# A hybrid GLA / short-convolution layer on 8 cores: the two sample steps of the mixing stage reordered

**Profile.** One profiled execution on the slowest core, in us unless ns is written; L12 is line 12 of the kernel. 1 busy time (PEld: TensorE's weight loads), 2 busy tenths in 40 slices (PEclk: granted clock), 3 DMA queues, 4 the chain that ended last, 5 costly groups with the idle time before them and its releaser, 6 DMA issues.

```text
span 889.1 us, 16966 instructions; the slowest of 8 cores (872.9 to 889.1 us)
## 1 busy us (share of the span) xinstructions
PE 813.7 (92%) x6093; PEld 565.7 (64%) x6102; DVE 408.3 (46%) x863; ACT 315.9 (36%) x624; POOL 235.5 (26%) x254
## 2 busy tenths in 40 slices
PE   0267999999899999899999999999999999999995
PEld 0145888888677777656655656565656565665884
DVE  0324757658739573834323632353144515431622
ACT  1033534623635333533333442244135313521411
POOL 4422454443345443302231021112102120202001
PEclk9999999999988888889999999999999999999998
DMA  9999966283231404898892300030002001100101
GB/s 158 192 173 210 176 158 101 82 179 96 97 98 49 143 20 88 137 190 141 195 161 50 143 2 1 1 142 1 1 36 107 2 1 58 62 1 1 72 2 48
DMA packets 22594, 79.47 MB, mean 89 GB/s; under 512 B 2160, under 2 KB 13296, under 8 KB 15984
## 3 DMA queue, kind: packets, MB, share of 16 engines
q0 software_dynamic: 5328, 37.78, 26.1%
q1 hardware_dynamic: 17184, 40.60, 13.2%
HBM read 96.04 MB, written 20.12 MB: 131 GB/s over the span
## 4 chain that ended last, share of the span: by engine, by line
PE 79%; DMA 12%; issue 2%; POOL 2%; DVE 2%; ACT 2%; another core or an unknown queue 1%; DVEq 0%; POOLq 0%; ACTq 0%; SPq 0%
PE pb L528 24%; PE pb L546 22%; PE pb L286 16%; PE pb L463 7%; DMA mem<-w_in 5%; DMA mem<-w_down 4%; PE pb L327 3%; DMA x1d<-mem 2%; PE pb L426 2%; DMA mem<-x1d 1%; PE pb L316 1%; PE pb L299 1%; PE pb L556 1%; POOL mem L1256 0%
## 5 line engine op out<-in xcount | busy, mean ns | idle before, releaser
L528 PE MATMUL pb<-mem 128*128 128x384 bf16 (+1 forms) x1536 | 243.0, 320 | 0.0
L546 PE MATMUL pb<-mem 128*128 128x384 bf16 (+1 forms) x1536 | 237.6, 317 | 1.6 <-DMA mem<-w_down 1.6
L528 PEld LDWEIGHTS pb<-mem 128*128 128x128 bf16 x1536 | 151.5, 99 | 90.4 <-issue 2.5
L546 PEld LDWEIGHTS pb<-mem 128*128 128x128 bf16 x1536 | 150.1, 98 | 88.2 <-issue 2.9
L286 PE MATMUL pb<-mem 128*128 128x256 bf16 (+1 forms) x1440 | 168.0, 279 | 12.0 <-DMA mem<-w_in 10.8
L286 PEld LDWEIGHTS pb<-mem 128*128 128x128 bf16 x1440 | 139.4, 102 | 39.0 <-issue 19.4
L1120 DVE SCALAR_TENSOR_TENSOR mem<-pb,mem 128x384 bf16<-128x384 f32 (+1 forms) x192 | 102.2, 535 | 127.1 <-ACT mem L703 127.1
L703 ACT ACTIVATE mem<-pb 128x384 f32<-128x384 f32 (+1 forms) x192 | 90.1, 472 | 138.9 <-PE pb L528 90.9
L1132 DVE SCALAR_TENSOR_TENSOR mem<-pb,mem 128x384 f32<-128x384 f32 (+1 forms) x40 | 23.6, 591 | 145.2 <-PE pb L546 145.2
L710 ACT ACTIVATE mem<-mem 128x384 f32<-128x384 f32 (+1 forms) x48 | 24.2, 504 | 176.4 <-DVE mem L1132 142.4
L1346 POOL TENSOR_TENSOR mem<-mem 128x384 f32<-128x384 f32 (+1 forms) x36 | 34.3, 952 | 143.5 <-ACT mem L710 143.5
(11 more groups left out here) (130 smaller groups left out, 703.1 us busy)
## 6 DMA issues: line engine op xcount, KB each, us to landing
mem<-w_ada POOLq DMA_DIRECT2D x12, 1024.0 KB, 17.0
mem<-xpT SPq DMA_DIRECT2D x8, 1024.0 KB, 10.6
mem<-w_up POOLq DMA_DIRECT2D x8, 1024.0 KB, 13.9
mem<-w_down POOLq DMA_DIRECT2D x8, 1024.0 KB, 23.8
mem<-x1d SPq DMA_DIRECT2D x5, 1536.0 KB, 7.0
yT<-mem SPq DMA_DIRECT2D x10, 768.0 KB, 3.5
mem<-w_in POOLq DMA_DIRECT2D x6, 1024.0 KB, 56.6
x1d<-mem SPq DMA_DIRECT2D x10, 512.0 KB, 4.4
```

Source lines behind the costliest of these rows:

```text
L528: ins = e.matmul(pbs[f % 4][:, 0:T], lhsT=w[:, kc, :], rhs=h2T[b % 2][:, kc, 0:T], start=(kc == 0), stop=(kc == 7))
L546: ins = e.matmul(pbs[4 + g % 3][:, 0:T], lhsT=w[:, k, :], rhs=aT[:, k, 0:T], start=(k == 0), stop=(k == 31))
```

**Starting point.**

- time, median of 3 runs: 881.99 us (881.9 to 882.5)
- the profiled execution: 890.69 us; span of its slowest core (core 6) 889.1 us
- spans of cores 0 to 7 in it: 872.9, 878.3, 883.6, 881.6, 876.4, 881.4, 889.1, 886.3 us
- mean granted TensorE clock, cores 0 and 6: 0.986 and 0.958 of full speed
- TensorE busy: 813.7 us, 92% of the span
- VectorE, ScalarE, GpSimd busy: 46%, 36%, 26%
- chain that ended last: TensorE 79%, DMA 12%
- steps 5 and 6 on core 6: about 223 to 253 us and 253 to 294 us from the span's start

**Reference program.**

```python
D_MODEL = 1024; BATCH = 8; SEQ = 2048; DEC_BATCH = 128; DEC_SEQ = 8; GLA_HEADS = 4; GLA_CHUNK = 16; CONV_K = 3; D_FF = 4096

def step(S, inp):                       # gated linear attention, one chunk
    qc, kc, vc, gc = inp
    cum = jnp.cumsum(gc, axis=-2)
    last = cum[..., -1:, :]
    q_in = qc * jnp.exp(cum)
    k_in = kc * jnp.exp(-cum)
    k_out = kc * jnp.exp(last - cum)
    att = jnp.where(mask, jnp.einsum('bhtd,bhsd->bhts', q_in, k_in), 0.0)
    o = jnp.einsum('bhts,bhsv->bhtv', att, vc) + jnp.einsum('bhtd,bhdv->bhtv', q_in, S)
    S = jnp.exp(last[..., 0, :])[..., None] * S + jnp.einsum('bhsd,bhsv->bhdv', k_out, vc)
    return S, o

def mixer(h, gla_state, conv_state, ...):
    q, k, v, gz, r, bg, cg, hin = jnp.split(h @ w_in, idx, axis=-1)
    logd = jax.nn.log_sigmoid((gz @ w_gate_up + b_gate)) / GATE_NORM
    o, gla_new = gla_recurrence(q, k, v, logd, gla_state)
    o = rmsnorm(o, gla_norm_g) * jax.nn.silu(r)
    u_full = jnp.concatenate([conv_state, cg * hin], axis=1)
    yc = bg * sum(w_conv[j] * u_full[:, j:j + L] for j in range(CONV_K))
    return jnp.concatenate([o, yc], axis=-1) @ w_out, gla_new, u_full[:, -(CONV_K - 1):]

def layer(x, c, ...):
    sh1, sc1, g1, sh2, sc2, g2 = jnp.split((jax.nn.silu(c) @ w_ada + b_ada)[:, None, :], 6, axis=-1)
    m, gla_new, conv_new = mixer(rmsnorm(x, norm1_g) * (1 + sc1) + sh1, ...)
    x = x + g1 * m
    h = rmsnorm(x, norm2_g) * (1 + sc2) + sh2
    x = x + g2 * (jnp.square(jax.nn.relu(h @ w_up)) @ w_down)
    return x, gla_new, conv_new
```

**Change tried.** In step 5 VectorE computes the scan (the running sums of the gates) between the two state updates `S(4, 0)` and `S(4, 1)` and no longer behind them, and ScalarE computes the norm of the next block (`nln(6, 4)`) ahead of the exponentials of r and no longer between them. In step 6 ScalarE makes mask 3 ahead of the gate's exponentials; VectorE puts `rnd(2)` between the two taps of the convolution `z`; TensorE does `ss` behind `rnd(5)` and no longer ahead of the k and q projections. The output projection of the sample block begins with banks 4 and 7, and step 7's `gz`, which writes bank 4, waits for the first of its four results where it waited for the second.

```diff
--- before.py
+++ after.py
@@ -33,6 +33,10 @@
 
 def nk(i):
     return BT[i] // 128
+
+
+def OBK(m):
+    return (4, 7, 6, 5) if m == IS else (6, 4, 7, 5)
 
 
 def CH(i):
@@ -308,7 +312,7 @@
                 e.wait_ge(sem("q_h"), 2 * n + 2)
                 if n == 0:
                     e.wait_ge(sem("d_mod"), 4)
-                wait_pos(e, "d_out", 4 * (n - 2) + 2)
+                wait_pos(e, "d_out", 4 * (n - 2) + (1 if n - 2 == IS else 2))
                 if n == 0:
                     e.wait_ge(sem("d_wgz"), 2)
                 for kc in range(8):
@@ -463,7 +467,7 @@
                     return e.matmul(pbs[bank][:, cc * T:(cc + 1) * T], lhsT=wo[:, kc, j * 128:(j + 1) * 128], rhs=mixT[m % 2][:, kc, 0:T],
                                     start=(kc == 4), stop=(kc == 3))
 
-                for b, bank in enumerate((6, 4, 7, 5)):
+                for b, bank in enumerate(OBK(m)):
                     if bank in (6, 5) and m == IS:
                         e.wait_ge(sem("d_sadd"), 8)
                     elif bank == 6:
@@ -618,7 +622,7 @@
                     nss(n + 1, 4)
                 if n == 8:
                     n2ss(0)
-                if G:
+                if G and not sm:
                     ss(m, n)
                 if not P:
                     for f in range(12, 16):
@@ -627,6 +631,7 @@
                     kqproj(n, 0)
                     if sm:
                         rnd(5)
+                        ss(m, n)
                     kqproj(n, 1)
                     if sm:
                         rnd(6)
@@ -785,6 +790,8 @@
                                      bias=vec[:, VG + c:VG + c + 1]).then_inc(sem("a_el"), 1)
                     e.wait_ge(sem("a_el"), 2 * n + 2)
                     e.activation(out=fl(EL, 2 * T), in_=fl(EL, 2 * T), func=AF.Ln, bias=1.0).then_inc(sem("a_ln"), 1)
+                    if sm:
+                        kmask(3)
                     e.wait_ge(sem("d_scan"), n + 1)
                     wait_pos(e, "d_q", 2 * n)
                     e.activation(out=fl(EQ, 2 * T), in_=fl(CUM, 2 * T), func=AF.Exp, scale=-1.0 / 16).then_inc(sem("a_eq"), 1)
@@ -799,7 +806,6 @@
                     e.activation(out=el_o, in_=cl, func=AF.Exp, scale=-1.0 / 16).then_inc(sem("a_eq"), 1)
                     e.activation(out=fl(EL, 2 * T), in_=fl(CUM, 2 * T), func=AF.Exp, scale=1.0 / 16).then_inc(sem("a_eq"), 1)
                     if sm:
-                        kmask(3)
                         kmask(5)
                 if not P:
                     for f in range(4, 8):
@@ -810,6 +816,8 @@
                         if k == 0:
                             wait_pos(e, "q_og", CH(m))
                         e.activation(out=og[k], in_=pbs[7 if k == 0 else 5][:, :], func=AF.Square).then_inc(sem("a_osq"), 1)
+                if n == IS:
+                    nln(n + 1, 4)
                 if sm:
                     kmask(7)
                 if not P:
@@ -829,7 +837,7 @@
                         e.activation(out=er, in_=er, func=AF.Exp, scale=-1.0).then_inc(sem("a_er"), 1)
                         if sm and i == 0:
                             kmask(9)
-                        if i == 0 and n + 1 < NB:
+                        if i == 0 and n + 1 < NB and n != IS:
                             nln(n + 1, 4)
                         if i == 0 and n == 8:
                             n2ln(0)
@@ -1013,9 +1021,9 @@
                     e.tensor_tensor(out=us_[:, 2 * i:2 * i + 2, :, 2:10], in0=ps.rearrange("p a (s t) -> p a s t", s=16),
                                     in1=hin.rearrange("p a (s t) -> p a s t", s=16), op=ALU.mult).then_inc(sem("d_u"), 1)
 
-            def z(n):
+            def z(n, js=(1, 2)):
                 T = BT[n]
-                for j in (1, 2):
+                for j in js:
                     for cc in range(4):
                         w = vec[:, VW + 4 * j + cc:VW + 4 * j + cc + 1]
                         za = fl(ZA + cc * 4 * T, T)
@@ -1177,9 +1185,12 @@
                             if not P:
                                 for f in range(2 * k, 2 * k + 2):
                                     act2(0, f)
+                            if n == IS and k == 1:
+                                scan(n)
                             S(m, k)
                 if P:
-                    scan(n)
+                    if n != IS:
+                        scan(n)
                     u(n, 0)
                     if sm:
                         rnd(0)
@@ -1189,9 +1200,12 @@
                     if 1 <= n <= 4:
                         modv(2 + 2 * n, 4)
                         modv(3 + 2 * n, 4, 68)
-                    z(n)
-                    if sm:
+                    if sm:
+                        z(n, (1,))
                         rnd(2)
+                        z(n, (2,))
+                    else:
+                        z(n)
                 else:
                     for f in range(4, 12):
                         act2(0, f)
```

**After the run.** The kernel needs nearly the same time, 0.23% less.

| | before | after |
|---|---|---|
| time, median of the runs taken side by side | 882.5 us | 880.56 us |
| ratio, 95% interval | | 0.9977 (0.9968 to 0.9986) |
| slowest core of the profiled execution | core 6, 889.1 us | core 2, 880.4 us |
| step 5, from its first `gz` matmul to step 6's, cores 1 to 5 | 28.75 to 28.96 us | 28.17 us (cores 3, 4, 5), 29.01 and 29.07 us (cores 1, 2) |
| step 6, counted in the same way, cores 1 to 5 | 39.87 to 39.99 us | 37.51 to 37.69 us |

The change made the kernel faster by 0.23%, 2.0 us (0.0023 x 882.5), with 1.2 to 2.8 us inside the interval. The lengths of the steps are differences between the starts of two `gz` rows; steps 3 and 4 measure 34.85 and 34.76 us on all cores of both profiles, within 0.02 us, so a change of 0.1 us can be read.

What follows compares the result with a forecast made beforehand. TensorE was taken to bound the kernel: about 0.7 us from step 5 and nearly nothing from step 6 made 0.7 to 1.2 us, most likely 0.8 us, so 881.2 us, range 879.4 to 882.8 us.

Steps and rivals of the forecast that it cites:

- the 0.7 us counted on from step 5: Step 5: the scan of 0.68 us leaves VectorE's chain ahead of the output projection, so the step ends about 0.7 us earlier.
- step 6, forecast as nearly nothing: Step 6: 0.95 us won ahead of round 1 less about 1.1 us given back; on faster cores perhaps 0.5 us won.
- Within 0.2%: Whole kernel: time within 0.2% of before, chance 0.66; faster by over 0.2% had 0.25, slower by over 0.2% 0.09.
- Step 5 ends on VectorE's chain: Step 5: the output projection waits 1.25 us for GpSimd's product, which waits for VectorE; some 4 us of waits around ss go.
- the new gap as a danger to the clock: Step 5: a new TensorE gap of over 2 us ahead of the last projections may cost clock and eat some gain.
- Mask 3 ahead of the exponentials removes the wait ahead of round 1: Step 6: the moved mask removes 0.95 us ahead of round 1, up to 1.79 us on a core at the higher clock.
- The gain is given back behind round 4: Step 6: round 5's mask comes 3.5 us behind the norm's start; TensorE waits, then still has ss, 1.31 us, to do.
- the forecast's strongest case for a slower kernel: Step 6: the given-back ss also finds a fallen clock, so the step loses 2.5 us and the time is 883.8 us.
- its second figure for the wait ahead of round 1: Step 6: the wait removed by moving mask 3, up to 1.79 us on a core at the higher clock.
- only TensorE sets the pace: Behind steps 5 and 6: nothing but TensorE sets the pace, given as the reason for most likely 0.8 us.

**Why the prediction was right on the time and wrong on step 6.**

The forecast was 881.2 us, 0.8 us less than 882 us, as likeliest, within 879.4 to 882.8 us; measured were 880.56 us beside 882.5 us, a ratio of 0.9977 (0.9968 to 0.9986). The time lies in the range, the direction holds, and the size is 2.0 us and not 0.8. That the time lies in the range is in part luck: the 0.7 us counted on from step 5 did not reach the core that is slowest after, and step 6, forecast as nearly nothing, gave 2.4 us. "Within 0.2%" was called likeliest, and the measured 0.23% is on the other side of that line, which the interval includes.

**The main cause** of the gain lies in step 6, which fell from 39.95 to 37.51 us on core 2, the slowest core after, while step 5 there went from 28.90 to 29.07 us. Together that is 2.27 us in one execution of each kernel, beside 2.0 us in the medians. What made the step shorter is shown; how much of it reaches the kernel's time is shown less well, and comes below. Two things make up step 6's 2.44 us:

1. About 1.5 us is the TensorE clock. Before, TensorE stood still for 1.78 us ahead of round 1, and then the granted clock was 0.66 of full speed on average over the next 5 us: in parts of it the clock was at the lower of its two levels, 1.2 and not 2.4 GHz. The 16 matmuls of the r projection took 2.99 us for 1.91, so the exponentials of r came late and VectorE waited 1.18 us for them. Filling that gap in the kernel before with 14 matmuls that nothing uses, round 1 at its old place, took step 6 to 38.44 us. So did luck: on core 0 of the kernel before, the clock stayed up behind the same gap, and its step 6 took 38.54 us. So did mask 3 and the divided convolution together (38.44 us).
2. The other 0.93 us is the end of the step (0.75 us on the core with the longest step 6 after). With the output order and the wait of `gz` put back in the changed kernel, the output projection waited 0.53 us and `gz` 0.54 us for VectorE, and step 6 took 38.44 us where it takes 37.51.

Point by point:

- *Step 5 ends on VectorE's chain, and only the scan's 0.7 us leaves it.* Right for a core whose clock came back in time, and there too large in size. The 2.19 us and the waits around ss vanished, and 1.08 and 2.63 us of new waits came ahead of the last two projections. But VectorE's chain became only 0.38 us shorter, since the second state update begins 0.76 us later behind the moved scan; on core 0 the step went from 28.54 to 28.19 us. On cores 1 to 5 it was 28.75 to 28.96 us before, and there TensorE went into the output projection without a wait: its clock had fallen behind the 2.19 us gap, and that, not VectorE's chain, set the end of the step. With 28.17 us on cores 3 to 5 after, the step is 0.6 to 0.8 us shorter there, of which 0.2 to 0.4 us is this clock. The forecast also named the new gap as a danger to the clock, and it was one: from the end of the 2.63 us gap to the end of the step the slowest core took 10.44 us and core 0 9.54 us, so its step took 29.07 us and all of the gain was gone.
- *Mask 3 ahead of the exponentials removes the wait ahead of round 1.* Right, but priced as a wait only. Its worth was in the fall of the clock behind the wait, which a core at a clock of 0.81 throughout could not show. And it needed its partner: mask 3 alone only moved the gap to round 4 (2.32 us), the clock fell there, and step 6 took 39.2 us. The division of the convolution, which the forecast had left out of the sum, is what keeps round 4's mask in time.
- *The gain is given back behind round 4, since ss no longer fills a wait.* This is the step that failed. The wait came as computed (2.12 us ahead of round 5), the clock fell behind it on all eight cores, and from round 4 to round 6 the core lost 2.6 us on its own schedule before. That is also the forecast's strongest case for a slower kernel, and its clock came true, its 2.5 us did not. TensorE did not set the end of the step; VectorE did, dense from 23.56 us into the step. With ss put back step 6 took 38.7 us on three of four cores and 37.50 us on the fourth, never less than the 37.5 us of the changed kernel: TensorE then waited 1.8 to 2.0 us ahead of round 7, and where the clock fell there, it fell with nothing behind to hide it.
- *The output order and the earlier gz.* The forecast does not name them, so its sum has them at nothing, without a reason. On core 6, from which the sum was made, there was no wait at that place: it ran at a clock of 0.81, TensorE came late and VectorE was always ready. On cores 1 and 2, at the full clock, both waits were in the trace, 0.53 and 0.54 us.

So the sum for step 6 went by one core, and that core was exceptional in this stage: its TensorE was slow enough to hide every wait for VectorE behind round 4. And core 0, from which the forecast took its second figure for the wait ahead of round 1, was the one core at the full clock on which the clock did not fall behind it.

The Trainium skill, in "TensorE: Matmul & The Clock Gate", Part 1, says that the engine's clock is gated by recent activity and that one and the same kernel comes out differently from run to run. The traces agree, and show it between cores of one execution: with mask 3 put back in the changed kernel, a wait of 1.78 us was followed by a granted clock of 0.76 on core 0 and 1.00 on core 2, and a later wait of 2.12 to 2.13 us in the same way by 0.76 and 1.00; step 6 took 40.33 and 37.49 us.

That step 6 carries time is best seen where mask 3 alone was put back in the changed kernel: in the traced execution the clock fell behind the old gap on two of four cores and step 6 took over 40 us there, and the slowest of the four took 882.55 us in the median, where the changed kernel with ss alone put back took 880.95 us and with the output order alone put back 881.1 us on the same chip.

What stays open: filling the gap shortened step 6 to 38.4 to 38.6 us on every core, from 39.9 to 40.0 us on five of them, but the time fell by 0.04% only (interval 0.15% less to 0.07% more), and mask 3 with the divided convolution, as short in step 6, gave 0.13% less (interval 0.04% to 0.22%). The mean of the eight cores' spans, which scatters less than the slowest one, was 876.1 and 876.2 us in these two against 876.3 us, with a standard error of 0.2 to 0.3 us of the difference. The kernel before was not traced beside them, so how often its clock fell there is not known. Behind the mixing stage the MLP begins while the DMA engines are busy for 0.8 to 1.0 of the time with its weights and blocks, and there the stretch from step 8 to the first final norm varied from 140.7 to 149.5 us between cores, before and after. How much of a gain is lost in it was not isolated. The forecast took it that behind these steps only TensorE sets the pace; in that stretch TensorE waited for GpSimd for 3.59 us at one place on the slowest core after. Of the changed kernel's single edits, step 5's pair was not undone on the chip; its 0.35 us rests on the two traces.

**What to carry to other kernels.**

Read a stage on every core before pricing an edit in it: a core at a lower clock hides the waits that the others have, and the core that was slowest in one execution need not be the one that counts. A gap in TensorE costs more than its length where the work behind it feeds the engine that ends the stage, and less where it does not, so follow the chain that ends the stage and ask of each gap what stands behind it. Where gaps can't be removed, their place can be chosen: 2.1 us in the middle of the step, ahead of work with slack, was free, and 2.0 us ahead of its last projection cost up to 1.2 us. And a shorter step is not yet a shorter kernel: with the gap filled step 6 took 38.4 to 38.6 us on every core, and the time fell by 0.04% only.

**What the runs showed of the hardware.**

- Gaps of 1.8 to 2.6 us on TensorE were sometimes followed by a fallen clock and sometimes not, often in one program and one execution: after 1.78 us, 0.76 over the next stretch on one core and 1.00 on another; after 2.63 us the next 16 matmuls took 1.86 us on one core, 1.61 on a second and 1.11 on a third. Behind 2.12 us it fell on all eight cores of the changed kernel in step 6. Behind 1.80 to 1.95 us, with mask 3 moved and the convolution divided in the kernel before, it fell on none of the five cores that had this gap; on the other three it had fallen earlier in the step, behind waits of 1.0 and 0.7 us close together.
- Where it fell, 16 matmuls of 128x256 took 2.3 to 3.6 us for 1.91, and the length of a 38 us step moved by up to 3.0 us.
- In the profile of before, cores 6 and 7 held a granted clock of 0.81 from 253 to 266 us and from 294 to 333 us, while cores 4 and 5 of the same die were at 1.00 in the same two stretches, and step 7 took 39.9 us on the two and 34.5 us on the others.
- The lengths are otherwise rigid: with the gap filled, step 6 took 38.44 us on six of eight cores to the hundredth.
